# Turning attention weights and expert activations without TensorE: cells moved between partition strips, then 32x32 blocks on VectorE

## The chip, the cores and the metric

The kernel runs as one program on one NeuronCore of a Trainium2 chip. The metric is the device time of one execution in microseconds. All arithmetic of size is float32.

## What is computed

One layer of a decoder for a prompt of 1024 tokens and 8 samples of 8 tokens each (64 rows, against 2048 cached positions), model width 1024, 8 heads of 64:

```
h  = RMSNorm(x);  [q|k|v|f|u|vb|ga|gb] = h @ w_in
A  = causal attention with forget gates: softmax(q.k/8 + sum of log f) @ v
B  = gelu(u) * (tril(W_s) @ LN(gelu(vb)) + b), chunks of 128 tokens
x1 = x + (sigmoid(ga) * (A @ w_up_a) + sigmoid(gb) * (B @ w_up_b)) @ w_o
x2 = x1 + MoE(RMSNorm(x1)): top 1 of 4 groups, then top 2 of its 8 experts,
     each (silu(h @ w_g[e]) * (h @ w_u[e])) @ w_d[e], width 512
y  = RMSNorm(x2 + sigmoid(RMSNorm(x2) @ w_ple_gate + b) * RMSNorm(p @ w_ple_proj))
```

The 32 experts have 6 MB of weights each, 201 MB in all, and each is read once.

## The kernel before

Tokens stand in 9 tiles of 128 (8 of the prompt, one with the 64 sample rows). Each engine has a program of its own, written out by hand, and they meet in semaphores; an engine that waits holds up all that stands behind it in its program. The stages follow one another: projections, chunk MLP, prompt attention, sample attention, merge, output projection, routing, experts, final.

**Prompt attention** (`stage_prompt_attention`). Work item m is one pair of heads and one tile of queries: 4 pairs x 8 tiles = 32 items, item m having n = m % 8 + 1 tiles of keys. TensorE makes the scores (L857, the causal mask L863). VectorE adds the forget bias and takes the minimum (L999). ScalarE makes the exponentials and their sum (L940). VectorE inverts the sum and scales the row (L1011, L1013). TensorE turns each 128x128 block of the weights (L874) into banks 4 and 5. ScalarE copies the turned blocks of the first head out (L949), VectorE those of the second (L1022). TensorE multiplies them with V (L887) into bank 6, and VectorE copies the result (L1027). Between these TensorE computes the gate logits of the merge (L902), 48 pieces, 1.5 per item, in half pieces, through the one bank 7, which ScalarE empties (L933). VectorE also turns some cached keys for the next stage (L1045).

**Experts** (`stage_moe`). The routed tokens lie in 24 units of 128 rows: 16 with one expert, 8 with two of 64 rows each; the order is single, single, double. Per unit GpSimd gathers 128 rows of 4 KB from DRAM (L1855). TensorE turns them (L2227), VectorE copies them with the norm's gain (L2327). TensorE makes gate and up (L2233), ScalarE the silu (L2301), VectorE the product (L2335). TensorE turns it (L2258), VectorE copies (L2341), TensorE makes down (L2272), ScalarE copies the result and stores it (L2308). A product of 512 columns is two instructions. The gate of unit u+1 is split around the turn of unit u. The weights come through a ring of 7 slots of 2 MB, 96 loads, issued by SP (L1803) as soon as the slot's last reader is done. The first five go to fixed experts, the sixth waits for the routing.

Of the kernel before, what the change touches and what calls it, by code (L numbers as in the profile page):

```python
# [48 lines left out]
BLK = P  # L49

# [90 lines left out]
def rows(x, at, n, width=None):  # L141
    return x[at:at + n, :]
# [12 lines left out]
def stage_front(nc, c):  # L155
# [56 lines left out]
    with nc.Block() as block:  # L212
        @block.sync
        def _(sp):
# [17 lines left out]
            with nc.allow_non_contiguous_dma(reason="gains by partition, once"):  # L232
                sp.dma_start(c.g_moe[:], c.norm_moe_g).then_inc(c.consts_in, 16)
                sp.dma_start(c.g_moe_rows[:], c.norm_moe_rows).then_inc(c.consts_in, 16)
                sp.dma_start(c.g_ple[:], c.norm_ple_g).then_inc(c.consts_in, 16)
            sp.dma_start(c.w_route[:, :, 0:NG], c.w_router_group).then_inc(c.consts_in, 16)
            sp.dma_start(c.w_route[:, :, NG:], c.w_router_expert).then_inc(c.consts_in, 16)
# [483 lines left out]
def stage_prompt_attention(nc, c):  # L721
# [18 lines left out]
    rc, scaled = c.sem("inv_done"), c.sem("p_scaled")  # L740
    tr_a, tr_b, ev_a, ev_b = c.sem("p_tr_a"), c.sem("p_tr_b"), c.sem("p_ev_a"), c.sem("p_ev_b")
# [27 lines left out]
    def piece(p):  # L769
        return p % NCOL, CUTS[p // NCOL], CUTS[p // NCOL + 1]  # L770

    with nc.Block() as block:
# [72 lines left out]
        def _(pe):  # L845
# [20 lines left out]
            def turn(m, half):  # L866
                n = parts_before(m) + half
                k0, k1 = 4 * half, min(4 * half + 4, m % NP + 1)
                for hl, (tr, ev) in enumerate(((tr_a, ev_a), (tr_b, ev_b))):
                    pe.wait_ge(scaled, 2 * m + hl + 1)  # L870
                    if n >= 1:
                        pe.wait_ge(ev, n)
                    for k in range(k0, k1):
                        done = nc.tensor.transpose(c.bank[4 + hl][:, (k - k0) * P:(k - k0 + 1) * P],  # L874
                                                   S[:, m % 2, hl, k * P:(k + 1) * P], c.ident[:])
                    done.then_inc(tr, 1)

            def weigh(m):
                pr, i = m // NP, m % NP
                pe.wait_ge(ev_a, parts_before(m + 1))  # L880
                pe.wait_ge(ev_b, parts_before(m + 1))
                if m >= 1:
                    pe.wait_ge(at_ev, m)
                for k in range(i + 1):
                    for hl in range(2):
                        r = slice(hl * DH, (hl + 1) * DH)
                        done = mm(c.bank[6][r, 0:P], V[:, k, (2 * pr + hl) * DH:(2 * pr + hl + 1) * DH],  # L887
# [3 lines left out]
            def gate_half(g):  # L891
# [4 lines left out]
                if g % 2 == 0:  # L896
                    if p % PER_BLOCK == 0:
                        pe.wait_ge(wg_in[blk % 2], 16 * (blk // 2 + 1))
                    if p >= 1:
                        pe.wait_ge(gate_ev, p)  # L900
                for k in range(4 * (g % 2), 4 * (g % 2) + 4):
                    done = mm(c.bank[7][:, 0:b - a], WG[blk % 2][:, k, q * P:(q + 1) * P], HT[p // NCOL][:, k, :],  # L902
# [4 lines left out]
            for m in range(N + 2):  # L907
                if m < N:
                    scores(m)
                    gate_half(3 * m)  # L910
                if m % 2 and 2 <= m:
                    weigh(m - 2)
                if 1 <= m <= N:
                    turn(m - 1, 0)
                if m < N:
                    gate_half(3 * m + 1)
                if 1 <= m <= N and (m - 1) % NP >= 4:
                    turn(m - 1, 1)
                if m % 2 == 0 and 2 <= m:
                    weigh(m - 2)  # L920
                if m < N:
                    gate_half(3 * m + 2)

        @block.scalar
        def _(act):
            s = nc.scalar

            def keep_gate(p):
# [4 lines left out]
                s.activation(RAW[:, p % NRAW, 0:b - a], c.bank[7][:, 0:b - a], ACT.Copy).then_inc(gate_ev, 1)  # L933
# [9 lines left out]
            def keep(m, half):  # L943
                n = parts_before(m) + half
                k0, k1 = 4 * half, min(4 * half + 4, m % NP + 1)
                act.wait_ge(tr_a, n + 1)
                if m >= 2:
                    act.wait_ge(pv, m - 1)
                s.activation(PT[:, m % 2, 0, k0:k1, :], c.bank[4][:, 0:(k1 - k0) * P].rearrange("p (k n) -> p k n", n=P),  # L949
# [1846 lines left out]
```

## Time and profile before

| | |
|---|---|
| time, median of 3 runs | 1885.07 us (1884.13 to 1886.02) |
| the profiled execution | span 1884.4 us, 23119 instructions; its own time was not taken apart from the runs, whose median lies 0.7 us above the span |
| TensorE products, weight loads | 1780.2 us busy (94%), 916.1 (49%) |
| VectorE, ScalarE, GpSimd | 577.3, 309.1, 197.0 us busy |
| moved by DMA | 426.46 MB, mean 226 GB/s |
| L902 gate logits | 253.9 us busy |
| L874, L2227, L2258 turns | 40.3, 26.0, 16.2 us busy (with the tails that overlap the next product) |
| L2233, L2272 expert products | 341.1, 171.7 us busy |

Spans are of one profiled execution. A busy share is an average over stages with different limits, so the stages are read one by one. In the row of a group, "idle before" is how long the engine sat idle ahead of it, and behind it stands what ended that. A busy time by line can overlap with that of the next line, since matmuls are pipelined.

### The profile page before, as it was taken

Reading aid. Unit: us, or ns where it says so; the run is one execution under the profiler, and the core shown is the slowest. Engines: PE = TensorE matmul, PEld = TensorE weight load, DVE = VectorE, ACT = ScalarE, POOL = GpSimd, SP = SyncE. Lnnn points to the kernel's source line nnn. Section 1 sums busy time; section 2 is a strip of 40 time slices with the busy share of each in tenths; the row PEclk is TensorE's granted clock in tenths of the full one; section 3 lists DMA queues with packets and bytes.
Section 4 is the critical chain, followed back from the end, with each engine's and each line's share of the span. In section 5 each row is a group of like instructions: output and inputs, shape, how many; then the busy total and the mean of one; then the engine's idle time right before and its main releaser. Section 6 shows DMA issues by size and latency. Waiting matters only on the chain. (4 is left out here: it accounts for less than half of the span.)

```text
span 1884.4 us, 23119 instructions
## 1 busy us (share of the span) xinstructions
PE 1780.2 (94%) x8719; PEld 916.1 (49%) x8719; DVE 577.3 (31%) x1154; ACT 309.1 (16%) x552; POOL 197.0 (10%) x309
## 2 busy tenths in 40 slices
PE   7999999899999997988799989999999999995997
PEld 4564554555566663444564445444444444442443
DVE  4301114333434354655222236111111111110565
ACT  1000001222223233322200114100000000000122
POOL 2000004200000002333100000100000000000330
PEclk9999999999999998999999998999999999998999
DMA  7012110344444529998722146899999999996342
GB/s 284 5 22 82 48 51 1 115 154 157 140 137 158 191 95 338 369 377 315 289 77 81 68 167 248 334 405 417 419 428 418 418 424 422 418 424 232 107 150 67
DMA packets 133089, 426.46 MB, mean 226 GB/s; under 512 B 24217, under 2 KB 62682, under 8 KB 120690
## 3 DMA queue, kind: packets, MB, share of 16 engines
q1 hardware_dynamic: 98242, 327.59, 45.6%
q0 software_dynamic: 19136, 66.63, 9.6%
q10 hardware_dynamic: 15600, 30.75, 4.3%
q8 instruction: 70, 1.15, 0.3%
q14 instruction: 41, 0.34, 0.1%
HBM read 374.14 MB, written 50.79 MB: 225 GB/s over the span
## 5 line engine op out<-in xcount | busy, mean ns | idle before, releaser
L2233 PE MATMUL psum<-arena 128*64 128x512 f32 (+1 forms) x1024 | 341.1, 595 | 1.4 <-DVE arena L2327 1.4
L902 PE MATMUL psum<-arena 128*128 128x384 f32 (+1 forms) x768 | 253.9, 476 | 3.9 <-ACT arena L933 3.9
L2233 PEld LDWEIGHTS psum<-arena 128*64 128x64 f32 (+1 forms) x1024 | 129.0, 163 | 179.1 <-issue 177.3
L902 PEld LDWEIGHTS psum<-arena 128*128 128x128 f32 x768 | 139.6, 191 | 77.5 <-issue 5.8
L2272 PE MATMUL psum<-arena 128*64 128x512 f32 (+1 forms) x512 | 171.7, 603 | 1.0 <-DVE arena L2341 1.0
L2272 PEld LDWEIGHTS psum<-arena 128*64 128x64 f32 (+1 forms) x512 | 66.6, 165 | 103.1 <-issue 103.1
L2592 PE MATMUL psum<-arena 128*128 128x512 f32 x256 | 113.7, 602 | 1.4 <-DVE arena L2618 1.4
L1692 PE MATMUL psum<-arena 128*128 128x512 f32 x256 | 113.0, 596 | 1.6 <-PEq L1513 1.6
L317 PE MATMUL psum<-arena 128*128 128x512 f32 x256 | 112.8, 598 | 0.0
L2327 DVE TENSOR_TENSOR arena<-psum,g_moe_rows 128x1024 f32<-128x1024 f32 x24 | 29.4, 1224 | 252.0 <-PE psum L2227 252.0
L2592 PEld LDWEIGHTS psum<-arena 128*128 128x128 f32 x256 | 48.8, 193 | 60.1 <-issue 60.1
L317 PEld LDWEIGHTS psum<-arena 128*128 128x128 f32 x256 | 48.4, 192 | 57.6 <-issue 57.6
L1217 PE MATMUL psum<-arena 128*128 128x512 f32 x160 | 73.4, 601 | 2.6 <-DVE arena L1414 2.6
L1692 PEld LDWEIGHTS psum<-arena 128*128 128x128 f32 x256 | 47.6, 190 | 57.9 <-issue 57.9
L1855 POOL DMA_INDIRECT arena<-moe_in,arena x24 | 23.5, 980 | 473.0 <-PE psum L2227 434.6
L940 ACT ACTIVATE arena<-arena 128x128 f32<-128x128 f32 (+7 forms) x64 | 49.1, 768 | 143.8 <-DVE arena L1004 80.4
L1182 POOL DMA_DIRECT2D arena<-in_cache_v x112 | 60.2, 538 | 116.4 <-PE psum L1286 109.5
L2301 ACT ACTIVATE arena<-psum 128x512 f32<-128x512 f32 x24 | 14.3, 597 | 338.0 <-PE psum L2233 338.0
L1400 DVE STREAM_TRANSPOSE arena<-arena 128x2048 f32<-128x2048 f32 x27 | 61.6, 2297 | 18.1 <-DMA arena<-in_cache_k 18.0
L2335 DVE TENSOR_TENSOR arena<-arena,psum 128x512 f32<-128x512 f32 x24 | 16.5, 687 | 147.9 <-PE psum L2233 147.9
L377 PE MATMUL psum<-arena 128*128 128x384 f32 (+1 forms) x192 | 58.7, 469 | 1.6 <-DVE arena L523 1.6
L342 PE MATMUL psum<-arena 128*128 128x384 f32 (+1 forms) x192 | 58.8, 469 | 0.0
(301 smaller groups left out, 1864.3 us busy)
## 6 DMA issues: line engine op xcount, KB each, us to landing
arena<-in_w_exp_gate SPq DMA_DIRECT2D x32, 2048.0 KB, 13.5
arena<-in_w_exp_up SPq DMA_DIRECT2D x32, 2048.0 KB, 14.1
arena<-in_w_exp_down SPq DMA_DIRECT2D x32, 2048.0 KB, 10.5
arena<-in_cache_v POOLq DMA_DIRECT2D x128, 256.0 KB, 9.1
arena<-in_cache_k SPq DMA_DIRECT2D x124, 256.0 KB, 9.5
arena<-in_w_in SPq DMA_DIRECT2D x24, 1024.0 KB, 6.1
moe_out<-arena ACTq DMA_DIRECT2D x24, 512.0 KB, 11.8
arena<-in_w_in SPq DMA_DIRECT2D x5, 2048.0 KB, 19.9
```

What stands on the lines that cost most here:

```text
L317: last = mm(c.bank[4 + r % 3][:, :], hidden_tile(HT, t)[:, k, :], W[:, n + 1, k, :], start=(k == 0), stop=(k == KD - 1))
L342: last = mm(c.bank[n % 4][:, 0:CUTS[sec + 1] - CUTS[sec]], W[:, 0, k, j * P:(j + 1) * P], HT[sec][:, k, :], start=(k == 0), stop=(k == KD ...
L377: last = mm(c.bank[4 + n % 3][:, 0:CUTS[sec + 1] - CUTS[sec]], W[:, 3, k, j * P:(j + 1) * P], HT[sec][:, k, :], start=(k == 0), stop=(k == ...
L902: done = mm(c.bank[7][:, 0:b - a], WG[blk % 2][:, k, q * P:(q + 1) * P], HT[p // NCOL][:, k, :], start=(k == 0), stop=(k == KD - 1))
L940: s.activation(S[:, m % 2, hl, 0:w], S[:, m % 2, hl, 0:w], ACT.Exp, bias=low[:, m % 2, hl:hl + 1], scale=-1.0, accum_out=total[:, m % 4, h ...
L1182: pool.dma_start(VC[:, ch, g, :], c.cache_v[bass.ds(numbers[ch][g] * P, P), :]).then_inc(v_in[ch], 16)
L1217: last = mm(c.bank[7][:, :], UP[col % 2][:, n, k, :], src[:, 4 * half:4 * half + 4, k, :], start=(k == 0), stop=(k == KF - 1))
L1400: v.transpose(keys, keys).then_inc(turned[b % 2], 1)
L1692: last = mm(c.bank[2 * (t % 2) + half][:, :], MT[:, k, t * P:(t + 1) * P], WO[:, k, half * 512:half * 512 + 512], start=(k == 0), stop=(k ...
L2233: last = mm(out[rows_, :], XT[:, u % 2, k, rows_], c.ring_tile(LOAD[kind, u, r])[:, k, :], start=(k == 0), stop=(k == KD - 1))
L2272: last = mm(y_ps[rows_, cols], ACT_T[:, k, rows_], c.ring_tile(LOAD["down", u, r])[:, k, cols], start=(k == 0), stop=(k == KF - 1))
L2592: last = mm(gate_ps[t % 2][:, half * 512:half * 512 + 512], XT[:, t % 2, k, :], c.wpg[half][:, k, :], start=(k == 0), stop=(k == KD - 1))
```

## The change

The three kinds of TensorE turns are gone. A 128x128 turn is split in two: other engines move 32-partition strips so that block (q, s) of 32x32 stands where block (s, q) was, and VectorE then turns each 32x32 block in place.

In the prompt attention the move takes the place of the scaling: each of 16 cells per head is multiplied with the inverse sum and written to its other strip, queries 0 to 63 by VectorE, 64 to 127 by ScalarE. Key tiles are taken with a stride so that one instruction covers all n tiles. The freed banks 4 and 5 serve as second banks for the output (6, 4) and the gate logits (7, 5), so TensorE's gate halves of an item stand in one run.

In the experts the input rows are stored in DRAM in an order (strip, chunk, column) and gathered in quarters: 4 indirect DMAs per unit with 128 rows of 1 KB. The quarter's row numbers come from four small products with a selection matrix and one VectorE step. VectorE multiplies with the gain and turns. The product of silu and up is made in 16 cells and turned, into a double buffer. Router weights and gains are loaded in the matching order, in 24 small DMAs instead of 3. The overflow path, which runs no iteration on these inputs, is adapted.

```diff
+    def cell(m, hl, q, s):
+        n = m % NP + 1
+        w = S[SW * q:SW * q + SW, m % 2, hl, 0:n * P].rearrange("p (k s d) -> p s k d", s=STRIPS, d=SW)[:, s]
+        return w, PT[SW * s:SW * s + SW, m % 2, hl, 0:n, SW * q:SW * q + SW]
...
             def weigh(m):
-                pe.wait_ge(ev_a, parts_before(m + 1))
-                pe.wait_ge(ev_b, parts_before(m + 1))
-                if m >= 1:
-                    pe.wait_ge(at_ev, m)
+                pe.wait_ge(turned, 2 * m + 2)
+                if m >= 2:
+                    pe.wait_ge(at_ev, m - 1)
...
             for m in range(N + 2):          # TensorE
                 if m < N:
                     scores(m)
-                    gate_half(3 * m)
-                if m % 2 and 2 <= m:
-                    weigh(m - 2)
-                if 1 <= m <= N:
-                    turn(m - 1, 0)
-                if m < N:
-                    gate_half(3 * m + 1)
-                if 1 <= m <= N and (m - 1) % NP >= 4:
-                    turn(m - 1, 1)
-                if m % 2 == 0 and 2 <= m:
+                if m >= 2:
                     weigh(m - 2)
                 if m < N:
-                    gate_half(3 * m + 2)
+                    for g in range(3):
+                        gate_half(3 * m + g)
...
+            def lay(m, hl):                 # ScalarE; VectorE: q in (0, 1), tensor_scalar
+                act.wait_ge(rc, 2 * m + hl + 1)
+                if m >= 2:
+                    act.wait_ge(pv, m - 1)
+                for q in (2, 3):
+                    for s_ in range(STRIPS):
+                        w, out = cell(m, hl, q, s_)
+                        s.activation(out, w, ACT.Copy, scale=inv[SW * q:SW * q + SW, m % 4, hl:hl + 1]).then_inc(laid_a, 1)
             for m in range(N + 1):
+                if m >= 2 and m % 2 == 0:
+                    keep_gate(3 * m // 2 - 1)
+                if m >= 1:
+                    lay(m - 1, 0)
                 if m < N:
+                    keep_gate((3 * m - 1) // 2 if m % 2 else 3 * m // 2)
+                if m >= 1:
+                    lay(m - 1, 1)
+                if m < N:
                     exp(m, 0)
                     exp(m, 1)
...
+            def turn(m, hl):                # VectorE
+                dve.wait_ge(laid_v, CELLS * (2 * m + hl + 1))
+                dve.wait_ge(laid_a, CELLS * (2 * m + hl + 1))
+                weights = PT[:, m % 2, hl, 0:m % NP + 1, :].rearrange("p k n -> p (k n)")
+                v.transpose(weights, weights).then_inc(turned, 1)
...
     def gather_rows(g, u):
-        g.indirect_dma_start(out=XG[:, u % 2, :], out_offset=None, in_=c.h2_d,
-                             in_offset=bass.IndirectOffsetOnAxis(ap=c.idx_i[:, b:b + 1], axis=0)
-                             ).then_inc(xg_in[u % 2], 16)
+        for q in range(STRIPS):
+            g.indirect_dma_start(out=XG[:, u % 2, q, :], out_offset=None, in_=quarters_of_rows,
+                                 in_offset=bass.IndirectOffsetOnAxis(ap=c.quarter_i[:, q, b:b + 1], axis=0)
+                                 ).then_inc(xg_in[u % 2], 16)
...
             for u in range(NUNIT):          # TensorE, experts
                 if u + 1 < NUNIT:
-                    gate(u + 1, range(4))
-                turn(u)
-                if u + 1 < NUNIT:
-                    gate(u + 1, range(4, KD))
+                    gate(u + 1, range(KD))
                 down(u)
-                if u + 2 < NUNIT:
-                    transposes(u + 2)
                 if u + 1 < NUNIT:
                     up(u + 1)
...
+            def lay_x(u):                   # VectorE, experts
+                v.tensor_tensor(XT[:, u % 2].rearrange("p k (q d) -> p q k d", q=STRIPS),
+                                XG[:, u % 2].rearrange("p (q k d) -> p q k d", q=STRIPS, k=KD),
+                                c.g_strips..., ALU.mult).then_inc(xt_set, 1)
+                turned = XT[:, u % 2].rearrange("p k n -> p (k n)")
+                v.transpose(turned, turned).then_inc(xt_done, 1)
             def multiply(u):
-                v.tensor_tensor(AC, SG, up_ps[:, :], ALU.mult).then_inc(act_done, 1)
+                for q in range(STRIPS):
+                    for s in range(STRIPS):
+                        v.tensor_tensor(ACT_T[SW * s:SW * s + SW, u % 2, :, SW * q:SW * q + SW],
+                                        SG[r, cols]..., up_ps[r, cols]..., ALU.mult).then_inc(act_done, 1)
+                v.transpose(turned, turned).then_inc(act_kept, 1)
```

How the instructions stand in a row. TensorE at the end of the prompt attention, the last item (m = 31) and the two drains behind it, before; L857 are scores, L863 the mask, L902 gate logits, L874 turns, L887 products with V:

```order
L857 MATMUL psum<-arena 128x512 x4
L863 MATMUL psum<-future_b,ident_b 128x128 x2
L902 MATMUL psum<-arena 128x320 x4
L887 MATMUL psum<-arena 64x128 x12
L874 MATMUL psum<-ident,arena 128x128 x8
L902 MATMUL psum<-arena 128x320 x4
L874 MATMUL psum<-ident,arena 128x128 x6
L902 MATMUL psum<-arena 128x320 x4
L874 MATMUL psum<-ident,arena 128x128 x16
L887 MATMUL psum<-arena 64x128 x30
```

The same place after (L875 scores, L881 mask, L892 products with V, L907 gate logits), with the item before it:

```order
L875 MATMUL psum<-arena 128x512 x2
L875 MATMUL psum<-arena 128x384 x2
L881 MATMUL psum<-future_b,ident_b 128x128 x2
L892 MATMUL psum<-arena 64x128 x10
L907 MATMUL psum<-arena 128x320 x12
L875 MATMUL psum<-arena 128x512 x4
L881 MATMUL psum<-future_b,ident_b 128x128 x2
L892 MATMUL psum<-arena 64x128 x12
L907 MATMUL psum<-arena 128x320 x12
L892 MATMUL psum<-arena 64x128 x30
```

The products with V of item m-2 now stand directly behind the scores of m, and the three half pieces in one run of 12 behind them.

ScalarE at the same place, after (L948 cells of one head, L930 gate pieces, L937 exponentials; before, one or two copies L949 of turned blocks stood where eight cells stand now):

```order
L948 ACTIVATE arena<-arena 32x6x32 x8
L930 ACTIVATE arena<-psum 128x320
L948 ACTIVATE arena<-arena 32x6x32 x8
L937 ACTIVATE arena<-arena 128x896 x2
L948 ACTIVATE arena<-arena 32x7x32 x8
L930 ACTIVATE arena<-psum 128x320
L948 ACTIVATE arena<-arena 32x7x32 x8
L937 ACTIVATE arena<-arena 128x1024 x2
L930 ACTIVATE arena<-psum 128x320
L948 ACTIVATE arena<-arena 32x8x32 x16
```

The copy of a gate piece stands between the cells of the two heads, and the exponentials of the next item behind both.

TensorE in the experts, two units, before (L2233 gate and up, L2227 and L2258 turns, L2272 down):

```order
L2233 MATMUL psum<-arena 128x512 x12
L2258 MATMUL psum<-ident,arena 128x128 x4
L2233 MATMUL psum<-arena 128x512 x4
L2272 MATMUL psum<-arena 128x512 x8
L2227 MATMUL psum<-ident,arena 128x128 x8
L2233 MATMUL psum<-arena 128x512 x8
L2233 MATMUL psum<-arena 64x512 x8
L2258 MATMUL psum<-ident,arena 128x128 x4
L2233 MATMUL psum<-arena 64x512 x8
L2272 MATMUL psum<-arena 128x512 x8
```

and after (L2245 gate and up, L2276 down):

```order
L2245 MATMUL psum<-arena 128x512 x24
L2276 MATMUL psum<-arena 128x512 x8
L2245 MATMUL psum<-arena 128x512 x8
L2245 MATMUL psum<-arena 64x512 x16
L2276 MATMUL psum<-arena 128x512 x8
```

Between down of unit u-1 and down of unit u stand now only up of u and the gate of u+1.

## Rows read from the trace of the kernel before

**Rows 1.** The page, busy time by engine and the DMA slices.

```profile
PE 1780.2 (94%) x8719; PEld 916.1 (49%) x8719; DVE 577.3 (31%) x1154; ACT 309.1 (16%) x552; POOL 197.0 (10%) x309
...
DMA  7012110344444529998722146899999999996342
```

**Rows 2.** Stretches: busy us by engine, clock, DMA share, GB/s.

```profile
344.40:702.20 357.80, 353.54 (x1828) 217.54 (x1828) 137.67 (x522) 95.62 (x225) 7.97 (x17) 1.00 0.45 149
...
1200.00:1220.00 20.00, 20.00 (x57) 9.36 (x57) 2.23 (x3) 1.62 (x2) 0.94 (x1) 1.00 0.83 313
...
1300.00:1320.00 20.00, 20.00 (x79) 8.28 (x79) 2.60 (x3) 1.62 (x2) 0.94 (x1) 1.00 1.01 428
```

**Rows 3.** Timeline of TensorE in the prompt attention: start, us, instruction.

```profile
598.13 1.04 PE L874 MATMUL psum<-ident,arena 128*128 128x128 f32 x8
...
599.01 2.32 PE L902 MATMUL psum<-arena 128*128 128x320 f32 x8
```

**Rows 4.** Timeline of the prompt attention's end: last scores, last output.

```profile
687.86 1.99 PE L857 MATMUL psum<-arena 64*128 64x512 f32 x8
...
706.50 0.29 DVE L1027 COPY arena<-psum 128x128 f32<-128x128 f32 x1
```

**Rows 5.** Groups: xcount | busy us, mean ns of one | idle before.

```profile
L1013 DVE TENSOR_SCALAR arena<-arena 128x128 f32<-128x128 f32 (+7 forms) x64 | 33.3, 520 | 2.3
...
L1022 DVE COPY arena<-psum 128x512 f32<-128x512 f32 (+3 forms) x48 | 26.7, 557 | 49.7 <-PE psum L874 49.4
...
L1013 DVE TENSOR_SCALAR arena<-arena 128x1024 f32<-128x1024 f32 x8 | 6.0, 753 | 0.3
...
L1013 DVE TENSOR_SCALAR arena<-arena 128x128 f32<-128x128 f32 x8 | 2.3, 286 | 0.3
...
L902 PE MATMUL psum<-arena 128*128 128x384 f32 x512 | 178.6, 495 | 3.7 <-ACT arena L933 3.6
...
L1400 DVE STREAM_TRANSPOSE arena<-arena 128x2048 f32<-128x2048 f32 x27 | 61.6, 2297 | 18.1 <-DMA arena<-in_cache_k 18.0
...
L1344 ACT ACTIVATE arena<-arena 32x256 f32<-32x256 f32 x16 | 6.6, 414 | 6.5 <-PEq L772 6.1
```

**Rows 6.** Timeline of TensorE in the experts.

```profile
1425.02 0.75 PE L2258 MATMUL psum<-ident,arena 128*128 128x128 f32 x4
...
1425.70 3.65 PE L2233 MATMUL psum<-arena 128*64 128x512 f32 x16
...
1436.26 1.04 PE L2227 MATMUL psum<-ident,arena 128*128 128x128 f32 x8
...
1437.23 10.72 PE L2233 MATMUL psum<-arena 128*64 128x512 f32 x40
```

**Rows 7.** The group of the gather's issue.

```profile
L1855 POOL DMA_INDIRECT arena<-moe_in,arena x24 | 23.5, 980 | 473.0 <-PE psum L2227 434.6 <-DVE arena L2137 38.0 <-issue 0.5
```

**Rows 8.** Timeline of SP's weight loads, three units apart.

```profile
1235.31 0.33 SPq L1803 DMA_DIRECT2D arena<-in_w_exp_gate  x1
...
1302.60 0.33 SPq L1803 DMA_DIRECT2D arena<-in_w_exp_gate  x1
```

**Rows 9.** DMA queues in 1300 to 1320: packets, MB, share of 16 engines.

```profile
q1 hardware_dynamic: 520, 7.49, 87.8%
...
q0 software_dynamic: 144, 0.52, 6.5%
```

**Rows 10.** DMA queues in 403 to 412, 1 KB rows.

```profile
q1 hardware_dynamic: 1263, 1.37, 49.9%
```

**Rows 11.** Last down weights: issue, landing over all, the product.

```profile
1683.64 8.09 SPq L1803 DMA_DIRECT2D arena<-in_w_exp_down  x2
...
DMA to landing us min/median/max: 7.3/10.5/17.7
...
1715.11 8.79 PE L2272 MATMUL psum<-arena 128*64 128x512 f32 x32 [0.99 <-DVE arena L2341]
```

**Rows 12.** Waits of SP's queue: us, times, longest.

```profile
SPq L241 <- PE psum L342: 20.4, 1, 20.4
```

More of the change, by code:

```diff
@@ L49 @@
 BLK = P
+STRIPS = 4
+SW = P // STRIPS
+QW = D // STRIPS
+NCONST = 3 * 2 * STRIPS + 4
 HT_AT = 0
@@ L138, in every, with by_strip @@
     return x.rearrange("p (m n) -> p n m", n=n)[:, k, :]
-def rows(x, at, n, width=None):
-    return x[at:at + n, :]
+def by_strip(x):
+    return x.rearrange("p (s d k) -> p s k d", s=STRIPS, d=SW)
 def hidden(c):
@@ L1031, in _ @@
                     bias(m)
-                    scale(m, 0)
                 if 1 <= m <= N:
-                    keep(m - 1, 0)
-                if m < N:
-                    scale(m, 1)
-                if 1 <= m <= N and (m - 1) % NP >= 4:
-                    keep(m - 1, 1)
-                if m >= 2 and m <= N:
-                    keep_out(m - 2)
+                    lay(m - 1, 0)
+                    lay(m - 1, 1)
+                    turn(m - 1, 0)
+                    turn(m - 1, 1)
+                if 2 <= m <= N:
+                    keep_out(m - 2)
+                if m < N:
+                    invert(m, 0)
+                    invert(m, 1)
                 for p, ch, at in EARLY_TURNS:
@@ L1869, in stage_route @@
     c.slot_i = view(c, T_AT + 20, 2, NT).bitcast(I32)
-    c.idx_i = view(c, T_AT + 3200, NB).bitcast(I32)
     c.idx = view(c, T_AT + 40, NB)
@@ L1892, in route_sync @@
         load_p(NP)
+        for j in range(STRIPS):
+            sp.dma_start(c.g_strips[SW * j:SW * j + SW], c.norm_moe_strips[j:j + 1].to_broadcast([SW, QW])
+                         ).then_inc(c.g_strips_in, 16)
         for i in range(3):
@@ L1993, in route_pe @@
             last.then_inc(idx_mm, 1)
+        pe.wait_ge(sel_done, 2 * STRIPS)
+        pe.wait_ge(c.idx_done, 1)
+        for q in range(STRIPS):
+            last = mm(c.bank[1][:, q * NUNIT:(q + 1) * NUNIT], SEL[:, q], c.idx[:, 0:NUNIT], start=True, stop=True)
+        last.then_inc(quarter_mm, 1)
         projections(range(MID, NT))
@@ L2217, in landed @@
                     pe.wait_ge(c.ring_in[i % RING], 16 * (i // RING + 1))
-            def transposes(u):
-                pe.wait_ge(xg_in[u % 2], 16 * (u // 2 + 1))
-                if u >= 1:
-                    pe.wait_ge(xt_done, u)
-                else:
-                    pe.wait_ge(c.e_squared, NP)
-                for k in range(KD):
-                    last = nc.tensor.transpose(x_ps[:, k * P:(k + 1) * P], every(XG[:, u % 2, :], KD, k), c.ident[:])
-                last.then_inc(xt_tr, 1)
             def product(out, u, kind, ks):
@@ L2249, in up @@
                 if u >= 1:
-                    pe.wait_ge(act_done, u)
+                    pe.wait_ge(act_done, CELLS * u)
                 product(up_ps, u, "up", range(KD)).then_inc(up_mm, 1)
-            def turn(u):
-                pe.wait_ge(act_done, u + 1)
-                if u >= 1:
-                    pe.wait_ge(act_kept, u)
-                for k in range(KF):
-                    last = nc.tensor.transpose(turn_ps[:, k * P:(k + 1) * P], every(AC, KF, k), c.ident[:])
-                last.then_inc(act_tr, 1)
             def down(u):
```

190 lines of the change are left out of this document (92 added, 98 removed).

## The prediction, made before the changed kernel had run

> **What bounds the kernel.** I read the page first: TensorE is busy 1780.2 of 1884.4 us and every other engine under a third of the span [rows 1]. So one asks in which stage an instruction taken from TensorE lets the next one start earlier. The slices of DMA say where that could fail: about 9 tenths through the whole expert stage, four to seven in the middle of the prompt attention [rows 1]. The stretches give it in numbers. In the prompt attention TensorE is busy 353.5 of 357.8 us, VectorE 137.7, ScalarE 95.6, DMA 0.45 of its time. In the experts TensorE is busy 20.00 of 20.00 us and DMA has a share of 1.01 at 428 GB/s [rows 2]: two resources are full at once there, and only one is relieved. The timeline then gives the price of a turn, the DMA view the price of a packet.
>
> **Prompt attention, removed.** Eight turns start at 598.13 and the next product at 599.01: 0.88 us, 0.11 each [rows 3]. (The timeline's 1.04 us of the same row counts the tail that overlaps.) There are 288. The last head pair's 30 start behind the last scores, where latency and not TensorE's stream counts; so 258 x 0.11 = 28.4 us come off before the last scores, now at 687.86 [rows 4]. VectorE loses 64 scalings (33.3 us) and 48 copies (26.7 us) [rows 5], ScalarE 48 copies.
>
> **Prompt attention, added.** 1024 cells of 32 partitions by 32n elements (n = 1 to 8, mean 144 elements), half on VectorE, half on ScalarE, and 64 32x32-block turns on VectorE. No row has such a VectorE cell, but TENSOR_SCALAR between arenas takes 286 ns for 128 elements and 753 for 1024: 219 ns + 0.52 per element [rows 5]. A cell is 294 ns in the mean, 353 at n = 8; 512 are 151 us. The block turn is 2297 ns for 2048 elements, so 64 of mean 576 are 41 us. VectorE: 137.7 - 33.3 - 26.7 + 151 + 41 = 270 us, in a stage that TensorE needs for 357.8 - 32 = 326. ScalarE's nearest row is a copy-like ACTIVATE of 32x256, 414 ns [rows 5]; 512 of at most that are 212 us on top of less than 95.6, under 308. Neither sum exceeds 326, so the cells are hidden in bulk. What is late next is read slot by slot: behind the scores of m, TensorE now weighs m-2, then multiplies three half pieces of the gates in one run. For even m ScalarE must keep the gate piece that ends 8 gate products (8 x 349 ns = 2.8 us [rows 5]) before the slot's end, and only then lays out the second head of m-1. It is done 2.8 - 0.5 - 0.1 = 2.2 us before the slot's end plus 8 cells; for n = 8 that is 1.1 us behind it, the block turn (1.15 us) and handoff make it 2.4, and weigh(m-1) is due 0.4 behind it. So TensorE waits 2 us at each of three pair ends (m = 8, 16, 24), for smaller n nothing: 6 us. At n = 8 VectorE's own slot is 2.7 (bias) + 16 x 0.353 + 2 x 1.15 + 0.6 = 11.2 us against TensorE's 11 to 12.4, a tie that only four m of 32 reach. The tail: from the last scores to the last output is now 706.50 - 687.86 = 18.6 us [rows 4]. Afterwards: 6.4 (scores, products of m = 29, half a gate piece and its copy), 3.1 (cells of m = 30), 2.4 (exponentials), 0.3, 16 x 0.414 = 6.6 (cells of both heads), 1.2 (turn), 2.1 (products): 22.1, so 3.5 more. The stage: -28.4 + 6 + 3.5 = **-19 us**. Bounds: -32 if nothing waits; +5 if a cell costs 0.41 us, as ScalarE's row does at the largest n, and VectorE is the longer engine. I take the value between, since the VectorE rows are the nearest.
>
> The Trainium skill, "VectorE: DVE Perf Modes", section on the TRN2 errata, speaks against the change: a fixed latency is paid per instruction, and it advises tiles of 512 elements or more. By its cycle table (58 + FD/Accel) the 512 cells would be about 69 us, an estimate; by the rows' fixed 219 ns they are 151. The trace agrees with the rule in kind and is dearer in size.
>
> **Experts, removed.** Eight input turns take 1436.26 to 1437.23, 0.97 us; four of the activations 1425.02 to 1425.70, 0.68 us [rows 6]: 1.65 us x 24 = 40 us of TensorE's stream. VectorE's new work per unit is a 1024-wide multiply (about 1.2), its turn (1.15), 16 products of 128 elements and a turn of 512 (0.6). The nearest row for 128 elements is 286 ns [rows 5], so 4.6 us; multiply to turned is 5.2 us, covered by the next unit's gate of 6.9 us (16 x 0.43). If a cell costs 0.4 us that cover is gone.
>
> **Experts, what is late next.** Three units repeat every 1302.60 - 1235.31 = 67.3 us [rows 8]; TensorE would then need 67.3 - 3 x 1.65 = 62.4. DMA: weights take 87.8% of 16 x 20 us for 7.49 MB [rows 9], 37.5 engine-us per MB; 12 loads of 2.097 MB are 944. A gather takes 6.5% of 320 = 20.8 [rows 9], a store, of the same size, as much: six are 125. Together 1069, over 16 engines 66.8 us of the 67.3. The gathers now come as 512 packets of 1 KB instead of 128 of 4 KB. Nearest row: gate weights in 1 KB rows, 1263 packets for 49.9% of 9 x 16 us = 57 ns each [rows 10]; 512 are 29.1 instead of 20.8. The period becomes (1069 + 25)/16 = **68.4 us**: DMA bounds it, and TensorE waits some 6 us in each. So the 40 us are not banked. What is banked is the lead: weights now land long before use. The last down weights, issued 1683.6 and 1691.4, land after 7.3 us at the least, 10.5 in the median [rows 11]; I take 1700, while their product starts at 1715.11 and takes 8.79 [rows 11]. Afterwards they land at 1700 + 8 x 1.1 (longer periods) - 3 (the ring starved at 1200 to 1220, share 0.83 [rows 2]; it turns over sooner) + 2 (below) = 1708, and TensorE ends at 1708 + 8.8 = 1717 instead of 1723.9: **-7 us**. Bounds: -34 if DMA yields more and TensorE stays the bound (40 less the last unit's chain, 5.2 us with no gate behind which to hide); worse than 0 from the third rival on.
>
> The Trainium skill, "DMA: Bandwidth & Descriptors", section "Where 436 GB/s comes from", gives 435 GB/s as the ceiling of the fabric and about 358 as HBM's share per core. The trace is above the second (428) and under the first. By the first a period is an estimated 65.1 us plus 1.6 for the small packets, which would give back 14 us more.
>
> **The rest.** Of the index chain: four small products and a VectorE step before the first gather, and eight gathers of 0.98 us [rows 7] instead of two; that starts the gathers about 2 us later and ends their issue some 8 us later, under TensorE's projections, and delays the routed loads 2 us. The first unit's input is ready about when it is now. SP issues 22 more small loads in the front, about 10 us, in a wait of 20.4 us for the projection [rows 12]. The H2 layout changes only reading order in an ACTIVATE that has slack. Sum: -19 - 7 = -26 of a span of 1884.4, 1858.4; the runs' median lies 0.7 above that span, so **1859 us**.
>
> **Rivals.** (1) TensorE stays the bound in the experts: for it speaks that no expert product waits for a load today; against it that 66.8 of 67.3 us of DMA are already used. Then -19 - 34: 1832. (2) The cells decide. VectorE's other work is 270 - 151 = 119 us; from (326 - 119)/512 = 0.40 us per cell on, VectorE bounds the attention; at 0.46 the stage is as long as now and only the experts' 7 us remain: 1878. For it: ScalarE's 414 ns; against: VectorE's 286 to 353. (3) Slower: the gathers. If a scattered 1 KB packet costs near what a 4 KB one does (20.8/128 = 162 ns), a gather is 83 engine-us, a period 66.8 + 3 x 62/16 = 78.5, and eight are 90 us longer, less the lead: 1940. At 114 ns, twice the row, the period is 73.8: the experts end at 1700 + 52 - 3 + 2 + 8.8 = 1760, 36 later, and with -19 the time is 1902. It decides from 92 ns on, where the 19 us are used up. For it: gather rows are scattered and written by GpSimd's queue; against: the 57 ns row is also HBM to SBUF and saturated.
>
> **Numbers.** Forecast 0.50; (1) 0.20; (2) 0.18; (3) 0.10; the rest 0.02. This kernel's runs differ by 0.1%, so 0.2% (4 us) tells a change from none. Faster by more: forecast, (1) and nearly all of (2): 0.87; within: 0.03; slower: 0.10. The range takes in (1) to the edge and (2): 1832 to 1882.
>
> **What would show it.** Right: a 3-unit period of 67 to 69 us with DMA at 1.0 and TensorE waiting for weights (DMA named as releaser of the expert products), lead of the last load gone; attention about 339 us with waits of 2 us at pair ends and a later tail. Wrong: periods near 62 (rival 1), VectorE over 90% busy in the attention (2), packets of the gather queue near or above 92 ns (3), or a granted clock at 1.2 GHz for more than about 10 us of a period, which would make TensorE the bound again.

## The result, and the profile after

The changed kernel takes 1898.76 us (median, 1893.87 to 1901.25) against 1884.6 of the kernel before in the same rounds: ratio 1.0069, 95% interval 1.0051 to 1.0086. It is slower; 1859 was forecast. Of the profiled execution's 1899.1 us I show first the busy time by engine, against [rows 1].

```profile
PE 1733.3 (91%) x8151; PEld 872.6 (46%) x8151; DVE 885.4 (47%) x2002; ACT 506.5 (27%) x1016; POOL 269.4 (14%) x389
```

TensorE is busy 47 us less and the end is 15 us later, so some 62 us of new idle time must stand before it. In the prompt attention TensorE's waits grow from 4.7 us to 38.9 in the row below, in the experts (the wait before their first product included) from 3.2 to 27.1. The next view is the table of waits of TensorE up to the end of the prompt attention: what was waited for, us in total, times, longest. Before, the largest such row was 3.9 us.

```profile
PE psum L892 <- DVE arena L1019: 38.9, 21, 6.8
```

L892 is `weigh`, L1019 VectorE's block turn. The attention's end, in the timelines of TensorE and VectorE, against [rows 4]:

```profile
690.61 1.99 PE L875 MATMUL psum<-arena 64*128 64x512 f32 x8
...
695.40 6.73 PE L907 MATMUL psum<-arena 128*128 128x320 f32 x24
708.14 3.25 PE L892 MATMUL psum<-arena 128*64 128x128 f32 x28 [6.02 <-DVE arena L1019]
718.20 3.68 PE L892 MATMUL psum<-arena 128*64 128x128 f32 x32 [6.80 <-DVE arena L1019]
```

```profile
721.92 0.29 DVE L1023 COPY arena<-psum 128x128 f32<-128x128 f32 x1 [1.39 <-PE psum L892]
```

The last scores start 2.8 us later than before instead of 22 earlier, the last output 15.4 later. A group view of the stage shows a second loss, by TensorE's clock:

```profile
L892 PE MATMUL psum<-arena 128*64 128x128 f32 x576 | 48.1, 324 | 38.9 <-DVE arena L1019 38.9
```

The same 576 records were 38.5 us before, 278 ns each. The granted clock of 705 to 725 is 0.53, near the lower of its two levels (1.2 of 2.4 GHz), behind waits of 6 and 6.8 us. Now what the two cell engines say for themselves, groups of ScalarE and VectorE at the largest and the smallest size:

```profile
L948 ACT ACTIVATE arena<-arena 32x256 f32<-32x256 f32 x64 | 32.2, 503 | 3.8 <-DVE arena L1002 2.2
...
L948 ACT ACTIVATE arena<-arena 32x32 f32<-32x32 f32 x64 | 20.2, 316 | 3.7 <-DVE arena L1002 2.2
```

```profile
L1012 DVE TENSOR_SCALAR arena<-arena 32x256 f32<-32x256 f32 x64 | 22.0, 344 | 2.6 <-DVE arena L991 0.7
...
L1012 DVE TENSOR_SCALAR arena<-arena 32x32 f32<-32x32 f32 x64 | 14.9, 233 | 2.8 <-DVE arena L991 0.7
```

Over the stage's 377 us (344.85 to 721.90) ScalarE is busy 284.4 us and VectorE 274.4, so neither is full. Their waits (the same table as above, for ScalarE and for VectorE) name the place:

```profile
ACT arena L930 <- PE psum L907: 67.2, 24, 7.7
```

```profile
DVE arena L1019 <- ACT arena L948: 56.4, 20, 5.4
```

L930 is the copy of a gate piece. ScalarE stands before it for 67 us with half of the cells queued behind, VectorE stands before its turn for ScalarE's cells, TensorE before its products for the turn. ScalarE's timeline in two middle slots (n = 6 and 7):

```profile
498.22 3.78 ACT L948 ACTIVATE arena<-arena 32x192 f32<-32x192 f32 x8
504.86 0.49 ACT L930 ACTIVATE arena<-psum 128x384 f32<-128x384 f32 x1 [2.86 <-PE psum L907]
505.38 3.77 ACT L948 ACTIVATE arena<-arena 32x192 f32<-32x192 f32 x8
509.17 1.04 ACT L937 ACTIVATE arena<-arena 128x896 f32<-128x896 f32 x1
...
511.36 3.99 ACT L948 ACTIVATE arena<-arena 32x224 f32<-32x224 f32 x8
515.37 0.49 ACT L930 ACTIVATE arena<-psum 128x384 f32<-128x384 f32 x1
515.89 3.98 ACT L948 ACTIVATE arena<-arena 32x224 f32<-32x224 f32 x8
```

After the 2.86 us of idle time it never stands again up to 522: cells, exponentials, the next cells follow without a gap. What is lost before the copy isn't caught up, and TensorE, which needs some 11 us a slot, waits at the end of the chain.

The experts run from 1204.07 to 1738.04 us, 534.0 against 541.1 before, -7.1. Between lie 6 us more: the route stage's start moved 18.0 us where the attention's output moved 15.4, and the first expert product 21.3. Sum: 15.4 + 5.9 - 7.1 + 0.5 (the final stage) = +14.7 us of the span.

### The profile page after: what moved, and what is told of

It is laid out like the page before. It is cut to its first block and busy times, and to the rows that moved or that the text cites. A ratio compares the mean times of both kernels' runs of the same rounds, so it can differ in the third digit from the quotient of the medians.

```text
span 1899.1 us, 23303 instructions
## 1 busy us (share of the span) xinstructions
PE 1733.3 (91%) x8151; PEld 872.6 (46%) x8151; DVE 885.4 (47%) x2002; ACT 506.5 (27%) x1016; POOL 269.4 (14%) x389
## 5 line engine op out<-in xcount | busy, mean ns | idle before, releaser
L2245 PE MATMUL psum<-arena 128*64 128x512 f32 (+1 forms) x1024 | 339.1, 597 | 4.9 <-DVE arena L2333 4.7
L2345 DVE TENSOR_TENSOR arena<-arena,psum 32x128 f32<-32x128 f32 x384 | 143.4, 373 | 289.1 <-PE psum L2245 277.8
L907 PE MATMUL psum<-arena 128*128 128x384 f32 (+1 forms) x768 | 246.3, 477 | 2.5 <-DMA arena<-in_w_in 2.3
L2245 PEld LDWEIGHTS psum<-arena 128*64 128x64 f32 (+1 forms) x1024 | 132.8, 164 | 208.8 <-issue 207.2
L948 ACT ACTIVATE arena<-arena 32x128 f32<-32x128 f32 (+7 forms) x512 | 209.7, 410 | 21.0 <-DVE arena L1002 8.2
L2276 PE MATMUL psum<-arena 128*64 128x512 f32 (+1 forms) x512 | 174.6, 614 | 22.2 <-DVE arena L2350 9.0
L907 PEld LDWEIGHTS psum<-arena 128*128 128x128 f32 x768 | 145.0, 192 | 91.1 <-issue 8.1
L1012 DVE TENSOR_SCALAR arena<-arena 32x128 f32<-32x128 f32 (+7 forms) x512 | 149.9, 293 | 18.6 <-DVE arena L991 2.8
L1859 POOL DMA_INDIRECT arena<-moe_in,arena x96 | 93.7, 976 | 394.7 <-DVE arena L2327 334.2
L2276 PEld LDWEIGHTS psum<-arena 128*64 128x64 f32 (+1 forms) x512 | 69.2, 168 | 127.7 <-issue 127.7
L892 PE MATMUL psum<-arena 128*64 128x128 f32 x576 | 48.1, 324 | 38.9 <-DVE arena L1019 38.9
L2601 PEld LDWEIGHTS psum<-arena 128*128 128x128 f32 x256 | 48.9, 194 | 60.3 <-issue 60.3
L1690 PEld LDWEIGHTS psum<-arena 128*128 128x128 f32 x256 | 48.2, 193 | 58.8 <-issue 58.8
L1019 DVE STREAM_TRANSPOSE arena<-arena 128x128 f32<-128x128 f32 (+7 forms) x64 | 48.4, 770 | 57.4 <-ACT arena L948 56.4
L2305 ACT ACTIVATE arena<-psum 128x1024 f32<-128x1024 f32 x24 | 24.6, 1024 | 189.0 <-PE psum L2276 189.0
L327 PEld LDWEIGHTS psum<-arena 128*128 128x128 f32 x256 | 48.0, 191 | 57.0 <-issue 57.0
```

The costliest lines, as they stand in the source:

```text
L327: last = mm(c.bank[4 + r % 3][:, :], hidden_tile(HT, t)[:, k, :], W[:, n + 1, k, :], start=(k == 0), stop=(k == KD - 1))
L907: done = mm(c.bank[7 - 2 * (p % 2)][:, 0:b - a], WG[blk % 2][:, k, q * P:(q + 1) * P], HT[p // NCOL][:, k, :], start=(k == 0), stop=(k == ...
L948: s.activation(out, w, ACT.Copy, scale=inv[SW * q:SW * q + SW, m % 4, hl:hl + 1]).then_inc(laid_a, 1)
L1012: v.tensor_scalar(out, w, inv[SW * q:SW * q + SW, m % 4, hl:hl + 1], None, ALU.mult).then_inc(laid_v, 1)
L1690: last = mm(c.bank[2 * (t % 2) + half][:, :], MT[:, k, t * P:(t + 1) * P], WO[:, k, half * 512:half * 512 + 512], start=(k == 0), stop=(k ...
L1859: g.indirect_dma_start(out=XG[:, u % 2, q, :], out_offset=None, in_=quarters_of_rows, in_offset=bass.IndirectOffsetOnAxis(ap=c.quarter_i[: ...
```

## The experiments

All were timed in five rounds beside the kernel before; ratios are to it. `gate_last`, which is the changed kernel with one copy moved, is the base of plain_rows, best1, part_loads, whole_product, split_cells and gather_whole; each other one names its own.

**The attention alone, and all but the attention.** Whole function of the prompt attention exchanged between the two kernels.

```diff
 # attn_only: in the kernel before
-def stage_prompt_attention  (of before)
+def stage_prompt_attention  (of after)
 # no_attn: the reverse, in the changed kernel
```

> The kernel before with nothing changed but the prompt attention. If the budget read from the two traces holds (last attention product 15 us later, the sample stage's start 14 us later), this alone costs 14 us: 1898.5 us, 1896 to 1901. Rival: the later attention end is a follow of something else (the 22 more small loads in the front, the layout of the shared memory) and the attention alone gives the 19 us forecast: 1866.

> The changed kernel with the prompt attention of before: experts, gathers, router layout alone. From the traces: experts -7.1 us, route stage +3.3, merge and output stage +4.5: 1885 us, 1883 to 1888. Rival: the +4.5 between merge and route is a follow of the later attention, and the experts' gain stays: 1880 to 1881.

Measured: attn_only 1.0078 (1.0056 to 1.0099), +14.7 us of 1884.7; no_attn 1.0013 (0.9999 to 1.0026), +2.5. Both lie where the budget had them; the interval of no_attn takes in no change at all. The attention is the loss, and the traces show that most of the experts' 7 us is eaten up before the experts start (the 5.9 us above).

**The gate copy moved.**

```diff
                 if m >= 1:
                     lay(m - 1, 0)
-                if m < N:
-                    keep_gate((3 * m - 1) // 2 if m % 2 else 3 * m // 2)
-                if m >= 1:
                     lay(m - 1, 1)
                 if m < N:
                     exp(m, 0)
                     exp(m, 1)
+                    keep_gate((3 * m - 1) // 2 if m % 2 else 3 * m // 2)
```

> The changed kernel with one thing moved in ScalarE's order: the copy of the gate piece that stood between the cells of the first and of the second head now stands behind the exponentials. Theory A, the order: ScalarE stands 67 us, 24 times, before that copy for TensorE's gate products while cells wait behind it, and TensorE's 38.9 us of waits for the turned weights come from this; they go nearly all, with the slow clock behind them: 1862 to 1872 us. Theory B, the length of the loop: invert, 16 cells, two exponentials, invert again is 10 to 12 us long on ScalarE at large n, as long as TensorE's slot, and the order only moves the idle time: 1892 to 1899.

Measured: 1864.06 us, 0.9892 (0.9873 to 0.9911): 20 us faster than before, and against the changed kernel 0.9892/1.0069 = 0.982, 33 us. That is theory A. The same two rows of waits in it, TensorE's and ScalarE's:

```profile
PE psum L892 <- DVE arena L1017: 14.7, 5, 6.8
```

```profile
ACT arena L930 <- PE psum L907: 29.3, 13, 3.9
```

The 29.3 us that are left stand behind the cells and the exponentials. They don't pass on to TensorE, whose own waits are 14.7 us, 11.7 of them at the last two items. ScalarE's timeline one slot further on (n = 7 and 8), and TensorE's with the products of n = 6 and 7, before which the changed kernel stands 0.75 and 1.98 us:

```profile
497.72 7.50 ACT L948 ACTIVATE arena<-arena 32x224 f32<-32x224 f32 x15
505.24 1.15 ACT L937 ACTIVATE arena<-arena 128x1024 f32<-128x1024 f32 x1
...
507.52 0.47 ACT L930 ACTIVATE arena<-psum 128x384 f32<-128x384 f32 x1
508.63 0.49 ACT L930 ACTIVATE arena<-psum 128x384 f32<-128x384 f32 x1 [0.64 <-PE psum L907]
509.37 8.43 ACT L948 ACTIVATE arena<-arena 32x256 f32<-32x256 f32 x16 [0.25 <-DVE arena L1000]
```

```profile
499.12 1.53 PE L892 MATMUL psum<-arena 128*64 128x128 f32 x24
500.58 8.01 PE L907 MATMUL psum<-arena 128*128 128x384 f32 x24
...
509.16 1.75 PE L892 MATMUL psum<-arena 128*64 128x128 f32 x28
510.84 8.01 PE L907 MATMUL psum<-arena 128*128 128x384 f32 x24
```

No wait stands before `weigh` in these slots. The last scores and the last output (TensorE and VectorE):

```profile
660.19 1.99 PE L875 MATMUL psum<-arena 64*128 64x512 f32 x8
```

```profile
689.22 0.29 DVE L1021 COPY arena<-psum 128x128 f32<-128x128 f32 x1 [1.39 <-PE psum L892]
```

The last scores start 27.7 us before those of the kernel before, the last output comes 17.3 earlier: the end of the stage is 10.4 us longer than it was.

**Fewer cells.** In the changed kernel; half of ScalarE's weights are not laid, so this kernel only tells a price, what the cells cost.

```diff
                 for q in (2, 3):
-                    for s_ in range(STRIPS):
+                    for s_ in range(2):
```

> The changed kernel with 8 of ScalarE's 16 cells of the even rows, that is for each head 4 instead of 8: the cells of two strips of rows are left out for half of the column blocks, so those weights aren't laid. ScalarE loses 105 us of 296. Theory A (order): the copy still waits at the same place, behind it stand 4 cells instead of 8, 2 us shorter at the 16 even pairs: 1885 to 1890. Theory B (length of the loop): ScalarE's part falls below TensorE's slot for every n and TensorE's waits go: 1865 to 1875.

Measured: 1874.07, 0.9939 (0.9916 to 0.9962). That is B's number, yet it can't decide between the two: each slot's chain became 3.3 us shorter, which makes up for an idle time of 2.9 as well as for a chain too long. I had counted only the four cells behind the copy. TensorE's waits fell to 19.3 us, 9 times. So the length of the chain counts as long as the copy stands in its middle; that length alone doesn't hold TensorE is shown by gate_last, which has all the cells. Fewer cells gave 24 us back, the order 33.

**The attention of gate_last alone in the kernel before.**

```diff
 # in the kernel before
-def stage_prompt_attention  (of before)
+def stage_prompt_attention  (of gate_last)
```

> The kernel before with the changed prompt attention alone, ScalarE's gate copy behind the exponentials. In gate_last the last attention copy is at 689.2 us against 706.5 before, 17.3 less, and the whole kernel is 20.5 less. If the attention's gain carries to the end and the expert part is worth nothing on balance, as no_attn's ratio of 1.0013 says: 1865 to 1868, the same as gate_last. If the experts' -7 are there and something else of gate_last was bad luck of the clock: 1870 to 1873.

Measured: 1866.88, 0.9906 (0.9885 to 0.9926), -17.7 us; the interval overlaps that of gate_last. The new attention, rightly ordered, is worth about what the prediction gave for it (-19), though by luck in the split: last scores 27.7 us earlier where 22.4 were forecast, and an end 10.4 longer where 3.5 were. The rest of the change is worth nothing that can be told.

**The strided copy of the merge's rows, and a version meant to be better.** plain_rows leaves the rows in their order; the router then sees permuted rows and picks other experts, so only the trace up to the route stage counts, not its 2116 us.

```diff
 # plain_rows
-s.activation(H2[...].rearrange("p (s k d) -> p s k d", ...), by_strip(X1[:, t, :]), ...)
+s.activation(H2[:, t % 3, :], X1[:, t, :], ...)
 # best1: the same activation in two halves of 512 columns, each
 # released to TensorE by itself, and
-EARLY_TURNS = (..., (0, 0, 28), (1, 2, 30), ...)
+EARLY_TURNS = (..., (0, 0, 27), (1, 2, 28), ...)
```

> The kernel gate_last (1864 us) with ScalarE reading the rows of the merge in their own order again instead of with a stride of 8, so the router and the experts get permuted rows: a price, 1.15 us instead of 2.15 for each of nine. Theory A, the last of the nine is what costs: TensorE waits 2.8 us instead of 1.8 for it and then does the last turns and router products at half the clock (1.97 instead of 1.09 us, twice 1.93 instead of 1.07): 4 us less, 1859 to 1861. Theory B, the route stage starts 4 us later for another reason (22 more loads, four more block copies): 1863 to 1865.

> gate_last with two edits: the copy of the merge's rows in two halves of 512 columns, so that TensorE can turn the first half while the second is read (if the 2.8 us wait falls back under 2 us, the clock stays up: -4 us), and VectorE's two early turns of keys moved from the pairs 28 and 30 to 27 and 28, out of the last full loop before the end of the attention (-2.3 us at the most, since ScalarE's 8 us of cells stand beside it). Together 1858 us, 1856 to 1862. If the route stage is late for another reason: 1862.

Measured: best1 1867.39 us, 0.9902 (0.9883 to 0.992), not better than gate_last; 1858 was expected. The last copy and what TensorE does behind it, of gate_last (ScalarE, TensorE) and of plain_rows:

```profile
1105.17 2.13 ACT L1643 ACTIVATE arena<-arena,stat 128x1024 f32<-128x1024 f32 x1 [1.03 <-POOL stat L1621]
```

```profile
1107.36 1.58 PE L1661 MATMUL psum<-ident,arena 128*128 128x128 f32 x8 [2.75 <-ACT arena L1643]
```

```profile
1099.91 1.15 ACT L1643 ACTIVATE arena<-arena,stat 128x1024 f32<-128x1024 f32 x1 [1.03 <-POOL stat L1621]
```

```profile
1101.11 1.97 PE L1660 MATMUL psum<-ident,arena 128*128 128x128 f32 x8 [1.77 <-ACT arena L1643]
```

The same place in the kernel before:

```profile
1122.56 1.09 PE L1665 MATMUL psum<-ident,arena 128*128 128x128 f32 x8 [1.77 <-ACT arena L1648]
```

The stride costs 1.0 us on the path (2.13 against 1.15). Theory A, that the longer wait makes the clock fall, isn't borne out: after the same 1.77 us of waiting the turns took 1.97 us in plain_rows and 1.09 before. In best1 the first wait was back to 1.83 us and the router's products still took 1.93. From the last rstd on GpSimd to the start of the route stage it is 7.3 us before, 8.8 in plain_rows, 9.7, 10.5 and 11.4 in gate_last, best1 and no_attn: 1 us is the stride; up to 3 are products that take 1.93 us where they took 1.07, the clock's lower level, which differs from kernel to kernel. What sets it here stays open.

**DMA in the experts.** The last quarter of each tile keeps old weights: a price again. before_part_loads is the kernel before with the same edit.

```diff
-        eng.dma_start(tile(i), w[...] ...)
+        last = 3 * n // 512 if i >= RING else n // P     # 3/4 of the k blocks
+        eng.dma_start(tile(i)[:, 0:last], rows[:, 0:last])
```

> gate_last with every expert load from the eighth on cut to 3/4 of its bytes; the last quarter of each tile keeps old weights. Theory A, DMA sets the end of the expert stage: with DMA relieved TensorE paces every three units at 64.4 us, as it does now until the lead is used; 24 units then end some 10 us earlier, no wait for a weight is left: 1852 to 1856. Theory B, TensorE with its waits for VectorE's cells sets the pace throughout: 1862 to 1865.

> The kernel before with the same cut of the loads to 3/4. If TensorE alone bounds its expert stage, nothing moves: 1884 to 1886. If its expert stage already leans on DMA (the packets' share is 1.01 there too): up to 5 us less.

Measured: part_loads 0.988 (0.9857 to 0.9902), before_part_loads 0.9993 (0.9979 to 1.0008). The first is 1863.37 us, the number of theory B: the medians can't tell part_loads from gate_last. The profiles can. In the kernel before there is nothing to be had from fewer bytes. Stretches of gate_last, then of part_loads; columns as in [rows 2].

```profile
1354.00:1418.00 64.00, 62.76 (x194) 24.81 (x192) 29.55 (x57) 4.43 (x7) 11.43 (x12) 1.00 1.01 424
...
1546.00:1610.00 64.00, 60.19 (x186) 23.69 (x185) 29.51 (x57) 4.86 (x6) 9.03 (x11) 1.00 1.01 424
```

```profile
1354.00:1418.00 64.00, 62.79 (x194) 24.91 (x192) 29.53 (x57) 4.86 (x6) 11.43 (x12) 1.00 0.92 343
...
1546.00:1610.00 64.00, 62.80 (x194) 24.91 (x192) 29.52 (x57) 4.86 (x6) 11.42 (x12) 1.00 0.92 342
```

With full loads TensorE is slowed only late, when the lead is used up; with less it isn't. From the first product to the last: 530.9 us in gate_last, 526.4 in part_loads. By one profiled execution of each, DMA takes 4 to 5 us, not the 27 that lie between the forecast and rival 1.

**The cells in the experts.** whole_product puts the activations in the wrong places, a price; split_cells leaves nothing out.

```diff
 # whole_product: no cells
-for q ...: for s ...: v.tensor_tensor(ACT_T[strip s, :, block q], SG[...], up_ps[...])
+v.tensor_tensor(ACT_T[:, u % 2], SG, up_ps[:, :], ALU.mult)
 # split_cells: the product in place, then 8 cells each
+v.tensor_tensor(SG, SG, up_ps[:, :], ALU.mult)
+v.tensor_scalar(out, w, 1.0, None, ALU.mult)   # VectorE, q = 0, 1
+s.activation(out, w, ACT.Copy)                 # ScalarE, q = 2, 3
```

> gate_last with the 16 cells of the expert product replaced by one product of 512 columns straight into the tile that is turned, so the activations go to the wrong places (a price). VectorE's step from the up product to the turned block falls from 7.1 us to about 1.4. Theory A, the cells set what the experts gave: TensorE's 0.4 us of wait at each of 24 units goes (9 us), and 5.7 of the 7.4 us wait of the last unit; but DMA then sets the end, so between 5.7 and 15 us less: 1849 to 1858. Theory B, DMA alone sets the end from the moment when the lead is used up: only the last unit's 5.7 us or less, 1858 to 1862.

> gate_last with the expert product made whole in 0.7 us into the gate's own tile, and its 16 cells then copied from there, 8 by VectorE (286 ns each for 128 elements) and 8 by ScalarE (397 each, as in the attention): up product to turned block in about 0.7 + 3.3 + 0.7 + handoffs = 5.0 us instead of 7.1, under TensorE's 6.9 us of gate product. TensorE's 0.4 us waits go and 2.1 us of the last unit's 7.4. If DMA sets the end once the lead is used: 2 us less, 1862. If the waits for cells count in full: up to 10 less, 1854. If the copies on two engines cost as much as the products: 1864 to 1866.

Measured: whole_product 1858.64 us, 0.9849 (0.9828 to 0.9871), its experts 522.8 us instead of 530.9; split_cells 1864.97 us, 0.9886 (0.9867 to 0.9905), no different from gate_last, its experts 527.8. Two stretches of whole_product:

```profile
1226.00:1290.00 64.00, 64.00 (x196) 25.18 (x195) 13.64 (x12) 4.87 (x6) 11.45 (x12) 1.00 1.01 423
...
1546.00:1610.00 64.00, 61.60 (x187) 24.23 (x185) 13.65 (x12) 4.27 (x5) 10.02 (x11) 0.97 1.01 423
```

Without cells TensorE isn't held at all at first, and later it stands again. Of 8.1 us gained 5.6 are the last unit's wait (7.40 to 1.79 us), little comes from the other 23. That is theory B's number. That TensorE stands for weights from 1418 us on, having used up the lead sooner, is argued: the table of waits names no releaser for these 12.8 us, but they come back every 66.9 to 67.5 us, against 66.9 that the weights of a period need. In split_cells ScalarE's 8 copies (3.55 us) are the longer half against VectorE's 2.32; the last wait is 5.4 us.

**The gather.** The rows then lie wrong for the turn, a price; the index arithmetic of the quarters is left out too.

```diff
-for q in range(STRIPS):
-    g.indirect_dma_start(out=XG[:, u % 2, q, :], in_=quarters_of_rows, ...)
+g.indirect_dma_start(out=XG[:, u % 2] (whole), in_=c.h2_d, ...)
```

> gate_last with one gather of whole 4 KB rows for each unit instead of four of 1 KB quarters, and without the arithmetic of the quarters' indices; the rows then lie wrong for the turn (a price). The trace of after shows 1 KB packets at less than 57 ns, so nothing is to be had in the expert stage; in the route stage the index steps (1.6 us) and three issues of 1.25 us before the first unit's input go: 3 to 5 us less, 1859 to 1861. If the small packets do cost DMA time (rival 3 of the prediction): 10 us or more less.

Measured: 1859.38, 0.9847 (0.9824 to 0.9871), the lower edge of what was expected. From first gather to first expert product 11.9 us instead of 17.1; the experts 526.0 instead of 530.9. The gather queue in one 64 us stretch (packets, MB, share), gate_last and gather_whole:

```profile
q0 software_dynamic: 554, 1.49, 5.9%
```

```profile
q0 software_dynamic: 418, 1.52, 5.9%
```

The share is the same, and the view counts 136 packets more for three gathers, not 3 x 384. So the quarters take no more of the DMA engines. All queues together move 423 to 425 GB/s with them and 426 to 428 without, and TensorE's waits for down weights are 6.7 us with them and 3.4 without; that this is where the experts' 4.9 us lie is likely, not shown.

## Why the prediction was wrong

- **The attention, -28.4 removed: right.** TensorE's stream lost the 258 turns, and gate_last, with 3.0 us of waits ahead of its last scores, starts these 27.7 us earlier.
- **The cells' prices.** VectorE's 294 ns in the mean were 293. ScalarE's were bounded by 414; they are 316 to 503, 410 in the mean: the bound was broken from n = 5 on (423 ns; 503 at n = 8, at the very size of the row) and the sum (209.7 where at most 212 was reckoned) held, by luck. The Trainium skill, "VectorE: DVE Perf Modes", warns in its section on the TRN2 errata of a fixed latency per instruction; the trace agrees in kind (233 ns at 32 elements), and its cycle table's estimated 69 us for the 512 cells was 149.9.
- **The step that failed** is "So TensorE waits 2 us at each of three pair ends (m = 8, 16, 24), for smaller n nothing: 6 us." It asked whether one slot's cells come in time after the gate copy, and took ScalarE to start each slot afresh. But behind the second head's cells stand the exponentials, and behind their sum's inverse the next cells: a loop of 10 to 12 us at large n with a wait for TensorE in its middle. The delay is handed on. Measured ahead of the last scores were 26.1 us in 19 waits: 15.8 before the products of n = 7 and 8, and 10.3 at smaller n, where it had put nothing. `weigh` itself took 9.6 us more in all, 6.4 of them there, where they stood behind waits of 1.98 to 3.26 us. So the last scores start 2.8 us later instead of 22.4 earlier. One line moved gives 33 us back. The bound "+5 if a cell costs 0.41" reckoned throughput alone, so +15 lay outside of it.
- **The tail, +3.5: it was +12.7.** From last scores to last output it takes 31.3 us instead of 18.6, against 22.1 forecast; the last two waits are 12.8 us of it. The 9.2 us too little: ScalarE's cells of m = 30 end 3.4 us later than reckoned, the last inverses 2.2, since VectorE's turns of m = 30 stand before them; the 16 last cells take 8.4 us instead of 6.6, the turn 0.2 more, and the last products 3.7 instead of 2.1, at the lower clock. gate_last keeps most of this (29.0 us), and best1, which moves two key turns, has 11.2 us in its last two waits against 11.7.
- **The experts, -7: the size right by luck, two steps of it wrong.** TensorE's pace is 64.4 us a period at first (a gate load is issued at 1256.25 and at 1320.62), not 68.4, and not 62.4 either. DMA's need, from 24.09 MB of weights in 64 us of gate_last, is 66.9, as reckoned without the small packets. The lead covers the difference for five periods; from 1528 us on TensorE waits for down weights three times, 6.8 us in all, 67.2 us apart, which is DMA's pace:

```profile
1662.38 8.60 PE L2276 MATMUL psum<-arena 128*64 128x512 f32 x32 [3.00 <-DMA arena<-in_w_exp_down]
```

The Trainium skill, "DMA: Bandwidth & Descriptors", section "Where 436 GB/s comes from", has about 358 GB/s as HBM's share; the trace contradicts it with 424 GB/s and stays under the fabric's 435 of the same section. The up product of the last unit ends 13 us earlier relative to the first product, its cells give back 4.9 and the slower last product 1.0:

```profile
1720.88 6.35 DVE L2345 TENSOR_TENSOR arena<-arena,psum 32x128 f32<-32x128 f32 x16 [14.27 <-PE psum L2245]
```

```profile
1728.23 9.80 PE L2276 MATMUL psum<-arena 128*64 128x512 f32 x32 [7.40 <-DVE arena L2350]
```

The forecast had the end hang on the last load; that lands by 1721, before the turn is done. The cell with an operand in PSUM and a stride of 4 costs 373 ns, not 286, near the 0.4 us where the prediction said that "that cover is gone": 0.4 us of waits in each unit.

- **The rest, 2 us: it was 6.** The first gather comes 1.4 us later than the route stage's own shift, near the 2 of the forecast. The step "ready about when it is now" failed: the first input needs a product of 2.0 us and a turn of 1.25 on VectorE behind four landings, so the first expert product is 3.3 us late, and the merge's strided copy and the clock add the other 2.6:

```profile
1204.07 2.32 PE L2245 MATMUL psum<-arena 128*128 128x512 f32 x3 [4.66 <-DVE arena L2333]
```

- **Rivals.** (2) was the nearest: the cells do decide, though by their place in the order and not by their sum; its 1878 had no room for a loss. (3) was the one on the right side for the wrong reason: the gather queue's share is the same with either packet, and the experts pay 4.9 us for the quarters. (1) didn't happen, though not for DMA's sake alone: with DMA relieved in part_loads the experts are only 4.5 us shorter.

The version that beats both is gate_last, 1864 us; split_cells and best1 can't be told from it.

## What to carry to other kernels

When work is moved to an engine in order, don't compare its busy sum with the stage: write its loop out, from an instruction back to the same one, and look for a wait for another engine in the middle of it. ScalarE, 75% busy (284.4 of 377 us), held up the engine that bounds the stage. A copy that nobody needs soon belongs behind the loop, not in it. And an end that hangs on a last unit is reckoned by that unit's chain: what hides behind the next unit's work has no next unit there.

## What of the hardware was unexpected

- A copy of 32 partitions by 32 to 256 elements on ScalarE, SBUF to SBUF, takes 316 to 503 ns, about 290 + 0.84 per element (an estimate from these two); VectorE's with a scalar factor 233 to 344.
- ScalarE's copy of 128 x 1024 with a read stride of 8 takes 2.13 us instead of 1.15. VectorE's product of 1024 elements, one operand read with that stride and the result written in runs of 32, takes 1.98; the earlier kernel's, contiguous and out of PSUM, 1.22. Which of the differences costs it isn't shown.
- After the same wait of 1.77 us TensorE's next eight turns took 1.97 us in plain_rows and 1.09 in the kernel before, so one profile's few microseconds there aren't the change's.
- All queues together hold 422 to 428 GB/s at a share of 1.01, with weights, gathers and stores mixed.
